# Moving the start of a ring of weight slots from 192 to 0 bytes past a multiple of 512

## The chip, the cores and the metric

One core of one Trainium2 chip runs the program. The metric is the time of one execution on the device in microseconds (us); lower is better.

## What is computed

A trunk of two encoder layers on 256 tokens of width 1,024, all in float32. Cut to what matters here:

```python
for l in range(2):
    h = rms_norm(x, attn_norm_w[l])
    proj = h @ w_in[l]                                  # 1024 x 2444
    x = x + concat([y_a, y_b, y_c], -1) @ w_out[l]      # three mixers read proj; 1024 x 1024
    h = rms_norm(x, ffn_norm_w[l])
    x = x + hierarchical_moe(h, ...)                    # 32 experts, each token goes to 2
return rms_norm(x, final_norm_w)
# one expert: (silu(t @ w_gate) * (t @ w_up) * weight) @ w_down
#             1024 x 512          1024 x 512           512 x 1024
```

An expert's three matrices are 2 MB each, so the 64 experts of the two layers are some 403 MB that must come out of HBM once. The other weights of the two layers are some 28 MB.

## The kernel before, in words

**The ring.** All large weights pass through one tile, `ring` (line 286): on each of the 128 partitions 11 slots of 16,384 bytes, one behind the other. Eight slots serve all the time, and three more (`late`, line 288) lie over tiles of the mixers and serve once the mixers are done with them. The list `WEIGHTS` (line 73) gives the order of the chunks: five pieces of `w_in`, two of `w_out`, then gate, up and down of each expert. `place_chunks` (line 163) gives every chunk a slot ahead of time: the one that comes free first.

**The loads.** One engine issues them all, SyncE (SP), in `load` (line 433). A chunk of an expert is one DMA of 2 MB (line 463, for two of three experts' chunks one on line 461 or 453 in the first and last expert of a layer, where they are cut in halves). Its source is contiguous: partition p gets 16,384 bytes in a row. A piece of `w_in` is cut into rows of at most 2,048 bytes, and one of `w_out` into rows of 4,096 bytes. Before a load SP waits until the chunk that held the slot has been used (`wait_freed`, line 465): for an expert's gate and up that is the end of the matmuls on line 622, for its down that of line 638. Up to ten or so loads are queued in the DMA engines ahead of need.

**The tensor engine (PE).** For each expert `gather` (line 590) picks up to 32 tokens out of `xh`, `hidden` (line 622; line 610 in the first and last expert) multiplies them with gate and up in 64 matmuls, whose moving operand is 256 columns read from two slots of the ring at once, `down` (line 638) has 32 matmuls of 256 columns from one slot, and `combine` (line 647) adds the result to the tokens. An expert with more than 32 tokens has extra passes over the same slots. In the mixers the projections (lines 710, 715, 720, 726) and the output projection (line 853) read the ring, and the transposes and attention do not.

**Where things lie.** The function `sb` (line 253) places a tile at the next free byte of a partition and rounds its size up to 64. The counter `base` (line 251) starts at 16,512. The tiles from `x` to `more` (lines 262 to 283) take 17,984 bytes, so `ring` begins at 34,496 = 67 x 512 + 192. A slot is 32 x 512 bytes, so all 11 slots begin 192 bytes past a multiple of 512 (and of 256). Everything that is placed behind the ring, or over its last three slots, counts from `base` too: the mixers' tiles, and `xh`, `Pw`, `Pb` of the experts. `x` and the small tiles that lie over it during the experts (`xg`, `actT`, `ysb`, `PwT`) begin 128 bytes past a multiple of 512. The last byte in use is 227,712, and 229,368 are to be had.

```python
251  base = [-(-nc.sbuf_base // 64) * 64]
254      size = math.prod(shape[1:]) * (2 if dt == BF16 else 4)
255      here = at[0] if at is not None else base[0]
257      (at if at is not None else base)[0] = here + -(-size // 64) * 64
283  more = sb("more", [1, 2 * NE + 1], I32)
286  ring = sb("ring", [P, RING + LATE, CHUNK])
288  late = [base[0] - (LATE - i) * CHUNK * 4 for i in range(LATE)]
456  src = (w_gate if part == "gate" else w_up)[li, n, :, :].rearrange("(p k) f -> p (k f)", k=KC)
463  sp_.dma_start(to, src).then_inc(signal, 16)
```

Of the kernel before, what the change touches and what calls it, by code (L numbers as in the profile page):

```python
# [245 lines left out]
def build_encoder(nc, x_in, cols, rows, w_in, w_out, w_router, w_gate, w_up, w_down, final_w, out):  # L246
    with ExitStack() as ctx:
# [3 lines left out]
        base = [-(-nc.sbuf_base // 64) * 64]  # L251

        def sb(name, shape, dt=F32, at=None):
            size = math.prod(shape[1:]) * (2 if dt == BF16 else 4)
            here = at[0] if at is not None else base[0]
            t = nc.alloc_sbuf_tensor_at(name, shape, dt, offset=here)
            (at if at is not None else base)[0] = here + -(-size // 64) * 64
            return t
# [24 lines left out]
        more = sb("more", [1, 2 * NE + 1], I32)  # L283


        ring = sb("ring", [P, RING + LATE, CHUNK])

        late = [base[0] - (LATE - i) * CHUNK * 4 for i in range(LATE)]
# [1302 lines left out]
```

## Time and profile before

| what | value |
|---|---|
| time, median of 3 runs | 1198.58 us (1197.28 to 1199.71) |
| the profiled execution's own time | 1195.88 us |
| its span, first to last instruction | 1194.2 us |
| instructions in it | 26,453 |
| PE / DVE / ACT / POOL busy | 78% / 30% / 17% / 1% of the span |
| moved by DMA | 436.17 MB, 365 GB/s over the span |
| granted clock of PE, mean | 0.904 |

The span is what the rows below are measured in; the execution's own time has 1.7 us more. PE is the matmul side of the tensor engine and PEld its weight loads; DVE, ACT and POOL are the vector, scalar and GpSimd engines, SP the queue that issues the loads. A stretch is given in us from the span's start.

### The profile page before, as it was taken

The page shows a single profiled execution, that of the slowest core. Times are in us where ns is not written, and L with a number is a line of the kernel's source. Part 1 is how long each engine was busy: PE and PEld are TensorE (multiplying, and loading weights), DVE is VectorE, ACT ScalarE, POOL GpSimd, SP SyncE. Part 2 cuts the span into 40 slices and gives each one's busy share as a digit, 9 for nine tenths or more (in the row PEclk, how much of TensorE's full clock was granted, in tenths as well). Part 3 has the DMA queues.
Part 4 walks back from the last instruction along what each step waited for, and adds up shares of the span by engine and source line. Part 5 has one row for each costly group of instructions (what it writes and reads, how often), then busy time and mean ns, then how long its engine had stood idle before and what let it go on. Part 6 is the DMA issues. An engine that isn't in the chain of part 4 may idle for free.

```text
span 1194.2 us, 26453 instructions
## 1 busy us (share of the span) xinstructions
PE 933.3 (78%) x11004; PEld 593.6 (50%) x11004; DVE 353.7 (30%) x1161; ACT 203.0 (17%) x600; POOL 8.0 (1%) x24
## 2 busy tenths in 40 slices
PE   7999989667668786796799998986667666665854
PEld 6887755334334443453388777443334333333532
DVE  4656352111112222132155654321111111111213
ACT  2366211000001010010024652110000000000001
POOL 2000000000000000000000000000000000000000
PEclk9998989888789998998899999898787888888988
DMA  9853389999999999999997235899999999999995
GB/s 328 313 234 142 109 337 426 426 426 426 426 425 423 426 426 425 401 423 428 409 374 312 82 131 232 349 424 426 427 426 426 427 426 426 428 423 427 425 425 215
DMA packets 50633, 436.17 MB, mean 365 GB/s; under 512 B 9408, under 2 KB 13760, under 8 KB 24640
## 3 DMA queue, kind: packets, MB, share of 16 engines
q1 hardware_dynamic: 50496, 434.26, 87.8%
q8 instruction: 96, 1.57, 0.5%
q14 instruction: 41, 0.34, 0.1%
HBM read 433.20 MB, written 1.05 MB: 364 GB/s over the span
## 4 chain that ended last, share of the span: by engine, by line
PE 48%; DMA 36%; issue 5%; DVE 5%; SPq 3%; DVEq 2%; ACT 1%; another core or an unknown queue 0%; ACTq 0%
DMA ring<-in_w_up 32%; PE ps L622 14%; PE ps L710 7%; PE ps L638 5%; PE ps L853 5%; DMA ring<-in_w_down 3%; PE ps L647 3%; PE ps L590 3%; PE ps L726 2%; SPq L461 1%; PE ps L610 1%; PE ps L715 1%; SPq L463 1%; DMA ring<-in_w_in 1%; PE ps L822 1%
## 5 line engine op out<-in xcount | busy, mean ns | idle before, releaser
L622 PE MATMUL ps<-ring,xg 128*32 128x256 f32 x4352 | 319.8, 457 | 174.5 <-DMA ring<-in_w_up 166.6
L622 PEld LDWEIGHTS ps<-ring,xg 128*32 128x32 f32 x4352 | 173.0, 131 | 304.5 <-issue 245.2
L1203 DVE SCALAR_TENSOR_TENSOR th<-th,ps 128x128 f32<-128x128 f32 x72 | 20.7, 288 | 592.3 <-ACT th L975 592.3
L638 PE MATMUL ps<-ring,actT 128*32 128x256 f32 x2304 | 139.5, 382 | 14.2 <-issue 12.9
L975 ACT ACTIVATE th<-ps 128x128 f32<-128x128 f32 x72 | 20.0, 278 | 514.9 <-PE ps L622 480.1
L638 PEld LDWEIGHTS ps<-ring,actT 128*32 128x32 f32 x2304 | 68.9, 109 | 75.6 <-DVE actT L1207 22.6
L590 PE MATMUL ps<-xh,Pb 128*32 128x256 f32 x1152 | 80.7, 397 | 24.5 <-issue 21.3
L710 PE MATMUL ps<-hT,ring 128*128 128x256 f32 x416 | 93.3, 381 | 1.3 <-ACT hT L1012 0.8
L710 PEld LDWEIGHTS ps<-hT,ring 128*128 128x128 f32 x416 | 78.0, 190 | 14.6 <-issue 4.0
L647 PE MATMUL ps<-ysb,PwT 32*128 32x256 f32 x992 | 71.5, 402 | 0.0
L590 PEld LDWEIGHTS ps<-xh,Pb 128*32 128x32 f32 x1152 | 39.4, 113 | 49.1 <-issue 26.0
L979 ACT ACTIVATE ysb<-ps 128x256 f32<-128x256 f32 x64 | 24.6, 384 | 224.4 <-PE ps L638 224.4
L853 PE MATMUL ps<-ring,hT 128*128 128x256 f32 x256 | 57.3, 381 | 2.0 <-DVE hT L1425 2.0
L647 PEld LDWEIGHTS ps<-ysb,PwT 32*128 32x128 f32 x992 | 45.2, 186 | 27.4 <-issue 25.9
L853 PEld LDWEIGHTS ps<-ring,hT 128*128 128x128 f32 x256 | 47.9, 190 | 8.5 <-DVE hT L1425 2.4
L1213 DVE STREAM_TRANSPOSE xg<-ps 128x256 f32<-128x256 f32 x72 | 29.8, 414 | 38.7 <-PE ps L590 38.7
L1190 DVE TENSOR_TENSOR Pw<-Pb,W 128x256 f32<-128x256 f32 x72 | 30.6, 425 | 6.7
L597 PE MATMUL ps<-ident,Pw 128*128 128x128 f32 x144 | 32.3, 306 | 0.0
L1215 DVE TENSOR_TENSOR xg<-xg,fnw 128x256 f32<-128x256 f32 x72 | 30.6, 425 | 5.4
L1075 ACT ACTIVATE pbuf<-pbuf,low 128x256 f32<-128x256 f32 x56 | 28.0, 500 | 22.0 <-DVE low L1386 20.4
L1207 DVE STREAM_TRANSPOSE actT<-th 128x128 f32<-128x128 f32 x72 | 29.3, 407 | 6.0 <-issue 0.8
L597 PEld LDWEIGHTS ps<-ident,Pw 128*128 128x128 f32 x144 | 14.7, 143 | 30.8 <-DVE Pw L1190 16.5
(259 smaller groups left out, 690.0 us busy)
## 6 DMA issues: line engine op xcount, KB each, us to landing
ring<-in_w_down SPq DMA_DIRECT2D x62, 2048.0 KB, 41.0
ring<-in_w_gate SPq DMA_DIRECT2D x60, 2048.0 KB, 45.0
ring<-in_w_up SPq DMA_DIRECT2D x60, 2048.0 KB, 46.5
ring<-in_w_in SPq DMA_DIRECT2D x6, 2048.0 KB, 16.5
ring<-in_w_out SPq DMA_DIRECT2D x4, 2048.0 KB, 19.6
ring<-in_w_gate SPq DMA_DIRECT2D x8, 1024.0 KB, 30.0
ring<-in_w_up SPq DMA_DIRECT2D x8, 1024.0 KB, 31.7
ring<-in_w_in SPq DMA_DIRECT2D x6, 1024.0 KB, 16.4
```

Source lines behind the costliest of these rows:

```text
L590: last = mm(b_prep[j * SLOTS:(j + 1) * SLOTS, 0:DQ], picks[:, t, :], xh[:, t, j * DQ:(j + 1) * DQ], start=(t == 0), stop=(t == TT - 1))
L597: last = tr(b_places[:, t * P:(t + 1) * P], weighted[:, t, :], ident[:, :])
L622: last = mm(b_gate[j * SLOTS:(j + 1) * SLOTS, 0:2 * GQ], tokens[:, k, :], ring[:, low:high + 1:high - low, o:o + GQ], start=(k == 0), stop ...
L638: last = mm(b_y[j * SLOTS:(j + 1) * SLOTS, 0:DQ], actT[:, c * SLOTS:(c + 1) * SLOTS], ring[:, slot, o:o + DQ], start=(c == 0), stop=(c == ...
L647: last = mm(ps[j][:, t * DQ:(t + 1) * DQ], places_[r, t, :], y[r, :], start=False, stop=False, skip_group_check=True)
L710: last = mm(bank[:, 0:SEQ], lhs, hT[:, k, :], start=(k == 0), stop=(k == KC - 1))
L853: last = mm(bank[:, t * DQ:(t + 1) * DQ], mixT[:, c, t * P:(t + 1) * P], w_half[c // OUT_ROWS][:, c % OUT_ROWS, j * DQ:(j + 1) * DQ], star ...
L1075: last = A(pb[:, t, :], pb[:, t, :], ACT.Exp, bias=low[:, u, t:t + 1], scale=-1.0, accum_out=den[:, u, t:t + 1])
L1190: return v.tensor_tensor(weighted[:, :, :].rearrange("p t (j s) -> p t j s", j=NQ), picks[:, :, :].unsqueeze(2).broadcast_to(four), W[:, : ...
L1207: v.transpose(actT[:, :].rearrange("p (c s) -> p c s", c=FC), th[:, :].rearrange("p (q c) -> p c q", c=FC)).then_inc(S["actT_ready"], 1)
L1213: v.transpose(to[:, :, :], b_prep[:, 0:DQ].rearrange("p (q k) -> p k q", k=KC))
L1215: v.tensor_tensor(to[:, :, :], to[:, :, :], fnw[:, :].unsqueeze(2).broadcast_to([P, KC, SLOTS]), ALU.mult).then_inc(S["xg_ready"], 1)
```

## The change

One line is added ahead of the ring's placement. It rounds the counter up to the next multiple of 512, from 34,496 to 34,816.

```diff
--- before.py
+++ after.py
@@ -283,6 +283,7 @@
         more = sb("more", [1, 2 * NE + 1], I32)
 
 
+        base[0] = -(-base[0] // 512) * 512
         ring = sb("ring", [P, RING + LATE, CHUNK])
 
         late = [base[0] - (LATE - i) * CHUNK * 4 for i in range(LATE)]
```

So the ring, and with it every tile that is placed behind it or over its last slots, lies 320 bytes further on. The tiles from `x` to `more` stay. No instruction, no wait and no order changes; the operands' addresses do.

## Rows read from the trace of the kernel before

**Rows 1.** The page: busy time, and the span in 40 slices.
```profile
PE 933.3 (78%) x11004; PEld 593.6 (50%) x11004; DVE 353.7 (30%) x1161; ACT 203.0 (17%) x600; POOL 8.0 (1%) x24
...
GB/s 328 313 234 142 109 337 426 426 426 426 426 425 423 426 426 425 401 423 428 409 374 312 82 131 232 349 424 426 427 426 426 427 426 426 428 423 427 425 425 215
```
**Rows 2.** The page: the chain that ended last, by engine.
```profile
PE 48%; DMA 36%; issue 5%; DVE 5%; SPq 3%; DVEq 2%; ACT 1%; another core or an unknown queue 0%; ACTq 0%
```
**Rows 3.** Windows of stretches: window, its us, busy per engine, PE clock, DMA share, GB/s.
```profile
165.00:319.00 154.00, 116.00 (x1652) 64.01 (x1644) 31.12 (x91) 13.38 (x40) 0.00 (x0) 0.87 0.99 417
319.00:490.00 171.00, 133.13 (x2077) 72.59 (x2080) 38.44 (x112) 16.32 (x48) 0.00 (x0) 0.95 1.01 425
490.00:495.00 5.00, 5.00 (x92) 2.71 (x88) 0.56 (x2) 0.28 (x1) 0.00 (x0) 1.00 0.70 292
495.00:590.00 95.00, 73.87 (x1130) 41.69 (x1130) 20.32 (x60) 8.72 (x26) 0.00 (x0) 0.91 1.01 423
756.00:1180.00 424.00, 298.30 (x4178) 166.68 (x4176) 76.97 (x225) 32.52 (x98) 0.00 (x0) 0.86 1.00 421
```
**Rows 4.** Waits of 760 to 1180 us: total us, times, longest.
```profile
PE ps L622 <- DMA ring<-in_w_up: 112.4, 23, 7.6
```
**Rows 5.** The chain in order of time, 200 to 340 us: start, us, what.
```profile
210.59 49.59 DMA ring<-in_w_up
...
270.63 48.64 DMA ring<-in_w_up
...
319.41 5.97 PE ps L622 x64
```
**Rows 6.** SP's own waits, 440 to 500 us.
```profile
SPq L463 <- PE ps L622: 56.7, 4, 34.0
```
**Rows 7.** PE's groups, 319 to 490 us: busy us, mean ns, idle before.
```profile
L622 PE MATMUL ps<-ring,xg 128*32 128x256 f32 x1024 | 62.7, 397 | 8.9 <-DVE xg L1215 4.4 <-DMA ring<-in_w_up 4.1 <-issue 0.4
L638 PE MATMUL ps<-ring,actT 128*32 128x256 f32 x512 | 30.9, 382 | 11.3 <-issue 11.2
```
**Rows 8.** The DMA view of 606 to 618 us.
```profile
DMA packets 2289, 4.65 MB, mean 388 GB/s; under 512 B 38, under 2 KB 38, under 8 KB 2288
```
**Rows 9.** The DMA view of 845 to 1085 us.
```profile
DMA packets 7029, 102.29 MB, mean 426 GB/s; under 512 B 782, under 2 KB 782, under 8 KB 782
```
**Rows 10.** Single lines over the whole span: durations ns min/median/max.
```profile
L622 PE MATMUL ps<-ring,xg x4352: 376/379/636, 172.0 to 1165.4; 128*32 128x256 f32 x198
L638 PE MATMUL ps<-ring,actT x2304: 376/379/403, 169.8 to 1181.0; 128*32 128x256 f32 x192
L590 PE MATMUL ps<-xh,Pb x1152: 379/379/637, 159.1 to 1166.3; 128*32 128x256 f32 x192
L877 PE MATMUL ps<-x,ident x32: 379/379/463, 151.1 to 743.0; 128*128 128x256 f32 x32
```
**Rows 11.** PE's groups that read the ring, 0 to 160 us.
```profile
L710 PE MATMUL ps<-hT,ring 128*128 128x256 f32 x208 | 46.6, 381 | 0.5 <-DMA ring<-in_w_in 0.5
L853 PE MATMUL ps<-ring,hT 128*128 128x256 f32 x128 | 28.6, 381 | 1.0 <-DVE hT L1425 1.0
L726 PE MATMUL ps<-hT,ring 128*128 128x256 f32 x48 | 11.1, 383 | 0.0
L715 PE MATMUL ps<-ring,hT 128*128 128x268 f32 x32 | 7.6, 389 | 0.0
```

## The prediction

> **What bounds the kernel now.** I read the page first. PE is busy for 78% of the span, more than any other engine, so by this row alone one would call it the bound. The slices say otherwise: in 25 of the 40 the DMA engines move 423 to 428 GB/s, a rate that stands as still as a ceiling does [rows 1]. These are the two stages of the experts. The chain that ended last is 36% DMA and 48% PE, so the two share the path [rows 2], and the question is in which stretches a faster or slower transfer moves the end. The windows answer it, read together with who waits for whom.
>
> In layer 1, from 756 us to the last landing near 1180 us, the DMA share is 1.00 and PE is busy for 298 of 424 us [rows 3]; PE waited 23 times, 112.4 us in all, for a chunk of up weights [rows 4]. Nothing interrupts the transfers there, and the last chunk is used as soon as it lands. All 424 us go by the rate of the DMA engines.
>
> Layer 0 has three parts. From 165 to 319 us the DMA engines are full again (0.99), and the chain runs over two landings of 49 us each [rows 3, 5]. From 319 to 490 us they are full as well, but PE hardly waits for them: 4.1 us before line 622, and that is the wait which ends at 319.41 [rows 5, 7]. Here some experts need extra passes, and PE is behind. At the end of it SP waits 34.0 us for one expert to give its slots back [rows 6], the queue of loads runs dry, and the share falls to 0.70 for 5 us [rows 3]. This hole, some 1.5 us of idle transfer, separates what comes before: a faster DMA in 319 to 490 us makes the hole wider and the end no earlier. From 495 to 590 us the transfers are full and decide again. The path that goes by the rate is 154 + 95 + 424 = 673 us. So 1% of the rate is 6.7 us.
>
> **The change, part by part.** It removes no instruction and adds none. No wait, no semaphore, no issue on SP or POOL's queue is added or moved, and slots are given out as before. By the tiles' sizes the ring begins at 34,496 bytes and then at 34,816, so the line does move something: 320 bytes. What can change is the price of three things that carry an address.
>
> First, the writes of the DMAs into the slots. A 2 MB chunk is 128 rows of 16,384 bytes, and 16 engines at 426 GB/s take 16,384 x 16 / 426 = 615 ns for each [rows 9]; of the 7,029 packets there 782 are under 512 bytes and carry next to nothing. From 606 to 618 us nearly all packets are the 2,048-byte rows of w_in: 2,251 packets for 4.65 MB, at 388 GB/s [rows 8]. One takes 2,048 x 16 / 388 = 84.5 ns. The two give a slope: (615.4 - 84.5) / 14,336 = 0.0370 ns per byte, which is 432 GB/s, and a fixed 84.5 - 75.8 = 8.7 ns per packet. A start off a boundary is paid once per packet, so it can't cost more than this fixed part, and if it cost something for every 256 or 512 bytes it would sit in the slope, where a full slot then pays at most what separates 432 from the engines' own unknown ceiling. Upper bound of the gain: 8.7 / 615.4 = 1.4% of 673 us, 9.5 us. Lower bound: the aligned start is worse. The nearest row is the lowest slice of the full stretches, 423 against 426 [rows 1], which is 0.7%, a loss of 4.7 us. I take nothing. Packets of 2 KB and of 16 KB both start 192 bytes past a multiple of 512 and differ by a plain fixed part, and such a part is what every packet has for being set up; the rows hold no sign that some of it is the ragged start. No view has a large transfer to an address that is a multiple of 512, so this stays the main unknown.
>
> Second, PE's reads. Lines 622 and 638 read the ring at 192 past a multiple, line 590 reads xh at the same, line 877 reads x at 128 past. All four have a median of 379 ns [rows 10]. From 128 to 192 the start makes no difference; I take none for 0 either, with 3 ns (the step between 376 and 379) as the bound to both sides, and cost it in the third rival.
>
> Third, the tiles behind the ring that DVE and ACT use. They keep their multiple of 64. DVE is busy for 30% and ACT for 17% of the span [rows 1], so a few ns on an operation hide beside PE and DMA in the experts. I cost them at zero; if this cover were gone, in the mixers' chain of small steps, I have no row for a difference.
>
> The sum is 0. Against the profiled execution's own 1195.88 us (span 1194.2 and 1.7 around it) the changed kernel is at 1195.9. The median of the runs is 2.7 us above that execution, and the forecast stands against the median: 1198.6 us. Within 0.2% (2.4 us) is about what a measurement of this kernel can't tell from no change. That is 0.36% of the rate in the 673 us, or 2.2 ns of 615.
>
> **The rivals.** (a) **The ragged start costs time in every packet.** Then the 8.7 ns are partly or wholly its price. For it: the rate does stay below the slope's 432 GB/s. Against: a fixed part is there for short packets anyway, and if the start took all 8.7 ns there would be none left for setting up a packet. All of it gives 1198.6 - 9.5 = 1189.1 us; half gives 1193.9. The place to look is 756 to 1180 us.
>
> The Trainium skill has a rule for just this, on the page "DMA: Bandwidth & Descriptors", section "How a descriptor splits into AXI transactions": a transaction begins on a multiple of 256 bytes, and a descriptor that starts off one begins at the boundary below and pays beats of 32 bytes for what it does not use. By that rule 192 bytes are 6 beats on top of 512, 1.2%, and an estimate by it is a gain of 7.9 us, 1190.7 us. The section words it for reads, and here the shifted side is the written one; no row here shows which holds.
>
> (b) **The line does nothing**, since the ring already began on a multiple, or since a later rounding undoes it. The sizes speak against that, but its time is that of the forecast, 1198.6 us, and it could be told apart only by the addresses.
>
> (c) **PE's reads get slower**, because moving operand, stationary operand and landing rows now share a phase of the 512 bytes. In the DMA-bound stretches this hides: PE is idle for 126 of 424 us [rows 3]. It decides where PE is the path: in 319 to 490 us, with 1,024 + 512 matmuls on the ring [rows 7], and in the two mixers, with 208 + 128 + 48 + 32 = 416 each [rows 11]. That is 2,368 matmuls; at 3 ns each they cost 7.1 us, 1205.7 us, and from 1 ns each the kernel is measurably slower. Against it: 379 ns at two different phases [rows 10].
>
> **How the numbers follow.** No effect, with (b) in it: 0.64. Rival (a), anywhere between 2.4 and 9.5 us: 0.22. Rival (c) 0.08, and a DMA rate that falls towards 423: 0.06. So faster 0.22, same 0.64, slower 0.14. The range goes down to 1192.0, which takes in gains of up to two thirds of the fixed part (some 0.13 of the 0.22), and up to 1202.5, which takes in most of the loss at 423 GB/s and the first half of (c), some 0.07. With the 0.64 that is a little over 8 in 10.
>
> **What would show it.** Right: the full slices after read 425 to 427 again, the PE waits in layer 1 sum to some 112 us, lines 622 and 638 keep 379 ns. Rival (a): those windows read 428 to 432 GB/s, the waits for up weights shrink by about the gain of layer 1, the hole near 490 us gets wider and the last landing comes before 1177 us. Rival (c): medians over 379 on lines 622, 638, 710, and the stretch from 319 to 490 us gets longer while the rate stands. The forecast is wrong in its main step if packets of 16,384 bytes take over 2.2 ns more or less than 615.

## The result, and the profile after

| | before | after |
|---|---|---|
| time, median of 5 runs | 1198.58 us | 1192.36 us (1191.05 to 1193.9) |
| ratio of the runs, 95% interval | | 0.995 (0.9933 to 0.9967) |
| profiled execution's own time | 1195.88 us | 1192.36 us |
| its span | 1194.2 us | 1190.5 us |
| instructions | 26,453 | 26,453 |

The changed kernel is faster by 0.5%, 6.2 us by the medians and between 4.0 and 8.0 us by the interval. "No effect" was the forecast, so the forecast was wrong, and rival (a), that the ragged start costs time, came true with about half of the fixed part. (A start is called ragged where it lies off a multiple of 256 bytes; e2 and e3 below give that boundary.) All lines of the program are one further down, so line 622 of before is line 623 here.

The page of the changed kernel, busy time and slices, against [rows 1]:

```profile
PE 934.8 (79%) x11004; PEld 593.6 (50%) x11004; DVE 353.6 (30%) x1161; ACT 203.0 (17%) x600; POOL 8.0 (1%) x24
...
GB/s 339 344 194 143 107 341 427 430 430 430 429 427 428 429 429 427 396 428 429 415 396 273 83 131 211 355 427 430 429 430 430 429 430 428 430 430 429 429 425 209
```

The busy times are the same to within 1.5 us, with the same numbers of instructions. What changed is the last row: of the 25 slices that stood at 423 to 428, 20 now stand at 428 to 430. The same stretches by windows (window, its us, busy time per engine, PE clock, DMA share, GB/s), against [rows 3]; the last stretch is cut 4 us earlier, since the transfers end earlier. (For that reason its last number says little: up to 1176 us the kernel before moves 424 GB/s as well. The clean comparison comes below, from 845 to 1085 us.)

```profile
165.00:319.00 154.00, 116.01 (x1668) 64.69 (x1664) 31.10 (x91) 13.38 (x40) 0.00 (x0) 0.88 1.00 421
319.00:490.00 171.00, 134.60 (x2097) 73.28 (x2093) 38.45 (x112) 16.32 (x48) 0.00 (x0) 0.94 1.00 427
490.00:495.00 5.00, 5.00 (x92) 2.95 (x88) 1.75 (x5) 0.28 (x1) 0.00 (x0) 1.00 0.73 279
495.00:590.00 95.00, 74.53 (x1126) 40.70 (x1120) 19.11 (x56) 8.72 (x26) 0.00 (x0) 0.89 1.01 426
756.00:1176.00 420.00, 298.23 (x4156) 166.12 (x4152) 76.46 (x224) 32.05 (x96) 0.00 (x0) 0.85 1.00 424
```

PE's own reads of the ring cost the same as before. The single lines, against [rows 10] (durations ns min/median/max):

```profile
L623 PE MATMUL ps<-ring,xg x4352: 376/379/637, 171.8 to 1161.1; 128*32 128x256 f32 x198
L639 PE MATMUL ps<-ring,actT x2304: 376/379/403, 169.6 to 1177.4; 128*32 128x256 f32 x192
L591 PE MATMUL ps<-xh,Pb x1152: 376/379/636, 158.9 to 1162.0; 128*32 128x256 f32 x192
```

The medians are 379 ns at a start of 0 as they were at 192. With that rival (c), slower reads by PE, is out.

How much a row (one contiguous piece of a transfer, a packet in the views) gained is best read from bytes in a fixed time. The DMA view of the changed kernel, 845 to 1085 us, is the counterpart of [rows 9], and 603 to 612 us that of [rows 8]. (At 606 to 618 us the changed kernel is already at the 4,096-byte rows of w_out, so that window can't be compared.)

```profile
DMA packets 7077, 103.07 MB, mean 429 GB/s; under 512 B 782, under 2 KB 782, under 8 KB 782
```
```profile
DMA packets 1816, 3.67 MB, mean 408 GB/s; under 512 B 32, under 2 KB 32, under 8 KB 1815
```

In 240 us 102.29 MB became 103.07 MB, 0.76% more. With 16 engines a row of 16,384 bytes takes 16,384 x 16 bytes x 240 us / 103.07 MB = 610.4 ns, where it took 615.1 ns: 4.7 ns less. A row of 2,048 bytes takes 2,048 x 16 / 408 = 80.3 ns where it took 84.5 ns: 4.2 ns less. A row eight times as long saves about the same, so the price is paid about once per row. Whether at its start or at its end no run tells: the rows of 2,048 and 16,384 bytes are multiples of 256 long, so where the start is ragged the end is too.

These are averages. The trace also records how long each single packet took. In 845 to 1085 us, 6,231 of the 6,287 rows of 16,384 bytes took 611 or 612 ns after the change. Before it only 938 of 6,237 did; 3,513 took 613 to 617 ns and 1,745 took 618 to 625 ns. The means of all are 613.7 and 617.9 ns, 4.2 ns apart; for the rows of 2,048 bytes, from 560 to 640 us, they are 85.8 and 89.5 ns. So the ragged start is not one fixed sum: one row in seven pays nothing that shows and more than a quarter pays 7 ns or more. Which rows these are was not looked into.

### The profile page after: what moved, and what is told of

Same layout as the page of the kernel before. It is cut to its first block, busy times and chain, and to the rows that moved or that the text cites. A ratio compares the mean times of both kernels' runs of the same rounds, so it can differ in the third digit from the quotient of the medians.

```text
span 1190.5 us, 26453 instructions
## 1 busy us (share of the span) xinstructions
PE 934.8 (79%) x11004; PEld 593.6 (50%) x11004; DVE 353.6 (30%) x1161; ACT 203.0 (17%) x600; POOL 8.0 (1%) x24
## 4 chain that ended last, share of the span: by engine, by line
PE 48%; DMA 37%; DVE 5%; issue 5%; SPq 2%; DVEq 2%; ACT 2%; ACTq 0%
DMA ring<-in_w_up 36%; PE ps L623 14%; PE ps L711 7%; PE ps L639 6%; PE ps L854 5%; PE ps L648 3%; PE ps L591 3%; PE ps L727 2%; PE ps L611 2%; SPq L462 1%; PE ps L716 1%; DMA ring<-in_w_in 1%; SPq L464 1%; PE ps L823 1%; PE ps L773 1%
## 5 line engine op out<-in xcount | busy, mean ns | idle before, releaser
L623 PE MATMUL ps<-ring,xg 128*32 128x256 f32 x4352 | 319.9, 459 | 167.6 <-DMA ring<-in_w_up 162.8
L611 PE MATMUL ps<-ring,xg 128*32 128x256 f32 x256 | 22.8, 526 | 9.6 <-DMA ring<-in_w_up 7.2
```

Of the source, the lines that this page charges most:

```text
L611: last = mm(b_gate[j * SLOTS:(j + 1) * SLOTS, 0:2 * GQ], tokens[:, half * HALF + k, :], both[:, :, o:o + GQ], start=(half + k == 0), stop= ...
L623: last = mm(b_gate[j * SLOTS:(j + 1) * SLOTS, 0:2 * GQ], tokens[:, k, :], ring[:, low:high + 1:high - low, o:o + GQ], start=(k == 0), stop ...
```

## The experiments

The theory after the result, **A**: when the DMA engines are full, a row that is written to a start off some boundary pays a few ns about once, on average. Rival **B**: the gain comes from the tiles that moved along with the ring. Open were the boundary, whether the price follows the distance from it, whether it is paid once per row (A1) or along it (A2), and whether the read side pays too. Every kernel was timed beside the kernel before on the same chip. The rows shown for each are the window of 845 to 1085 us, with the rate as the last column.

**e1, the tiles alone.** The ring stays where it was and what lies behind it moves:

```diff
         xpad = sb("xpad", [P, CC, PAD], at=m)
+        m[0] += 320
...
-        m2 = [base[0]]
+        m2 = [base[0] + 320]
```

> The ring stays 192 bytes past a multiple of 512; only the tiles behind it (the mixers' small tiles, xh, Pw, Pb and the routing tiles) move on by 320 bytes. Theory A (the gain is in the DMA writes into the slots): 1198.6 us as before, full stretches at 426 GB/s. Theory B (the gain is in what the engines read and write in the moved tiles): 1192 us, still at 426 GB/s.

1198.52 us, ratio 0.9993 (0.998 to 1.0006). Without the ring's own move nothing is gained. The edit leaves out the mixers' tiles that lie over the ring's last three slots (`hT` and `xc`, for instance), which the change moves too; e4 and e10 below move those as well and gain nothing. So B falls.

```profile
845.00:1085.00 240.00, 158.68 (x2080) 87.54 (x2080) 38.21 (x112) 15.98 (x48) 0.00 (x0) 0.82 1.01 426
```

**e2, e3, e4 and e10, the boundary.** The changed kernel with one more line, which puts the ring at 256, 128, 64 and 32 bytes past a multiple of 512:

```diff
         base[0] = -(-base[0] // 512) * 512
+        base[0] -= 256
```

(+= 128, += 64 and += 32 in the three others.)

> The ring begins 256 bytes past a multiple of 512. Theory A with a boundary of 256 bytes: 1192 us and 429 GB/s in the full stretches, the gain kept. Theory A with a boundary of 512 bytes: 1198 us and 426 GB/s. Theory B says nothing firm; between the two.

> The ring begins 128 bytes past a multiple of 512. Theory A with a boundary of 128 bytes: 1192 us, 429 GB/s. With a boundary of 256 or 512 bytes: back to 1198 us and 426 GB/s. If the price follows the bytes that lie between the boundary below and the start, it is 4 beats of 32 bytes in place of 6, a third of the loss gone: 1196.5 us.

> The ring begins 64 bytes past a multiple of 512. A flat price for any start off a boundary of 128 bytes or more: 1198 us and 426 GB/s, as before. A price that follows the bytes below the start (2 beats of 32 bytes in place of 6): 1194.5 us, 428 GB/s.

> The ring begins 32 bytes past a multiple of 512. If the price is flat for every start off a multiple of 256 bytes: 1198.6 us and 426 GB/s, as at 64 and 192. If starts off a multiple of 64 bytes cost more than that: under 425 GB/s and over 1201 us. If a distance of one beat of 32 bytes is too little to pay for: 1192 us.

| start past a multiple of 512 | median, us | ratio to before, interval | MB in 845 to 1085 us | GB/s |
|---|---|---|---|---|
| 0 (the change) | 1192.36 | 0.995 (0.9933 to 0.9967) | 103.07 | 429 |
| 256 | 1192.28 | 0.9939 (0.9922 to 0.9955) | 103.03 | 429 |
| 128 | 1197.81 | 0.9979 (0.9967 to 0.999) | 102.39 | 427 |
| 64 | 1198.52 | 0.9999 (0.9987 to 1.0012) | 102.35 | 426 |
| 32 | 1200.11 | 1.0005 (0.9992 to 1.0017) | 102.15 | 426 |
| 192 (before) | 1198.58 | 1 | 102.29 | 426 |

The ratio is the one to compare by, since the medians come from several chips. The windows of e2, e3, e4 and e10:

```profile
845.00:1085.00 240.00, 159.93 (x2092) 89.06 (x2096) 38.24 (x112) 16.00 (x48) 0.00 (x0) 0.82 1.01 429
```
```profile
845.00:1085.00 240.00, 157.95 (x2080) 88.04 (x2080) 38.26 (x112) 16.01 (x48) 0.00 (x0) 0.83 1.01 427
```
```profile
845.00:1085.00 240.00, 159.10 (x2080) 88.36 (x2080) 38.25 (x112) 16.02 (x48) 0.00 (x0) 0.83 1.01 426
```
```profile
845.00:1085.00 240.00, 160.57 (x2090) 88.64 (x2082) 38.42 (x113) 16.33 (x49) 0.00 (x0) 0.82 1.01 426
```

The boundary is 256 bytes; the 512 of the change is more than is needed. The price does not follow the bytes below the start: 32 and 64 cost what 192 costs, where a price in proportion would have taken a sixth and a third of it. At 128 the time is 0.2% under before, which e3 by itself could not tell from a price in proportion (1196.5 us was its figure, and 0.9979 of 1198.58 is 1196.1). The bytes tell against that: 102.39 MB is 0.1% over the 102.29 at 192, a seventh of the gain and not a third. In the record of single packets 2,502 of 6,245 rows took at most 612 ns there, more than the 938 of before. Why is not settled.

**e9, the same place within 256 bytes, elsewhere.** The change with `base[0] += 512` behind it.

> The ring begins on a multiple of 512 again, but 512 bytes further on than in the changed kernel. If only the start's place within 256 bytes counts: 1192.4 us and 429 GB/s in the full stretches, as the changed kernel. If it is the distance from the tiles ahead of the ring or the place in the memory as a whole: another time, up to 1198.6 us.

1191.93 us, ratio 0.9944 (0.9928 to 0.996), 429 GB/s. So the distance from the tiles ahead shows no part in it, and the gain comes back in a second, differently placed program.

```profile
845.00:1085.00 240.00, 161.69 (x2116) 90.18 (x2120) 38.27 (x112) 15.98 (x48) 0.00 (x0) 0.83 1.01 429
```

**e5 and e6, twice as many rows.** Each chunk of an expert is loaded by two DMAs with rows of 8,192 bytes, once with the ring as before and once as changed:

```diff
+                if part in ("gate", "up", "down") and TRANSFERS[li, part, n] == 2:
+                    half = CHUNK // 2
+                    sp_.dma_start(to[:, 0:half], src[:, 0:half]).then_inc(signal, 16)
+                    to, src = to[:, half:], src[:, half:]
                 sp_.dma_start(to, src).then_inc(signal, 16)
```

(`TRANSFERS` counts two for them.)

> Ring as before, 192 bytes past a multiple of 256, but every expert chunk is loaded as two DMAs with rows of 8,192 bytes. Theory A1 (the ragged start is paid once per row): each 16,384 bytes now pay the whole fixed part of 8.7 ns once more, 1.4% of the 673 us that go by the rate: 1208 us, 420 GB/s in the full stretches. Theory A2 (it is paid along the whole row, for every 256 bytes): the ragged part doesn't double, 1203 us.

> The same two DMAs per chunk with the ring at a multiple of 512. Both theories: only the set-up part (16,384-byte rows at 429 GB/s are 611 ns, 2,048-byte rows at 413 are 79.3 ns, so 3.4 ns are fixed) is paid once more: 1196 us, 427 GB/s. What tells A1 from A2 is the distance to the run with 192: 12 us by A1 (twice the 6 us of 16,384-byte rows), 6 us by A2.

At 192: 1211.2 us, ratio 1.0109 (1.0093 to 1.0125). At 0: 1200.08 us, ratio 1.0003 (0.9992 to 1.0015). They lie 1.06% apart, 12.7 us by the ratios, twice the 0.5% (6.2 us) of the long rows. That points to A1, but the times alone would not carry it: with twice the loads SP's queue is 16% and 15% of the chain in place of 3% and 2%, and the hole near 490 us is smaller (a DMA share of 0.99 and 0.96 from 490 to 500 us in place of 0.87), so the path is not quite the old one. The rates carry it. The DMA views of 845 to 1085 us, first at 192, then at 0:

```profile
DMA packets 13813, 100.77 MB, mean 420 GB/s; under 512 B 1530, under 2 KB 1530, under 8 KB 1530
```
```profile
DMA packets 14012, 102.19 MB, mean 426 GB/s; under 512 B 1555, under 2 KB 1555, under 8 KB 1555
```

100.77 MB in 240 us are 312.2 ns for a row of 8,192 bytes, 102.19 MB are 307.8 ns: 4.4 ns between them. With 4.7 ns at 16,384 bytes and 4.2 ns at 2,048 the price of the start is much the same for three lengths of row. Under A2 it would have been halved for the half rows. Both kernels missed their figures by some 3 us: the first was expected at 1208 us, the second at 1196 us. The second's set-up part was taken as 3.4 ns, from the window of 606 to 618 us, which holds other rows as told above. Two rows of 8,192 bytes take 615.6 ns against 610.4 ns for one of 16,384, so it is 5.2 ns. Over the 673 us those 1.8 ns are 2 us; the rest, and the first kernel's miss at the very 420 GB/s that were expected, stay open.

**e7 and e8, the read side.** The change, and then the kernel before, with each expert chunk read 192 bytes further on in HBM:

```diff
-                    src = w_down[li, n, :, :].rearrange("(p c) d -> p (c d)", c=FC)
+                    src = rows_of(w_down, li, n)
...
+            def rows_of(w, li, n):
+                size = D * FF
+                at = (li * NE + n) * size + (OFF if (li, n) != (DEPTH - 1, NE - 1) else 0)
+                return w.rearrange("l e a b -> (l e a b)")[at:at + size].rearrange("(p m) -> p m", p=P)
```

(`OFF` is 48 elements; gate and up alike. Nearly all experts now get weights that are not their own, so the two kernels compute something else.)

> Ring at a multiple of 512, but each expert chunk is read from 192 bytes further on in HBM (so the weights are not the expert's own; the last expert of layer 1 is left as it was). If the rule that a read which starts off 256 bytes pays the 6 beats below its start holds here: 1.2% of the rate, 424 GB/s and 1200 us. If only the written side matters: 1192.4 us, 429 GB/s. If it matters that both sides have the same phase: 1198 us.

> Ring 192 bytes past a multiple of 512 as before, and each expert chunk read from 192 bytes further on in HBM (the weights are again not the expert's own, but for the last expert of layer 1). If only the written side matters: 1198.6 us and 426 GB/s. If both sides having the same phase is what helps: 1192 us. If read and written side each pay: 1205 us.

Ring at 0: 1210.2 us, ratio 1.0094 (1.0078 to 1.0109). Ring at 192: 1217.32 us, ratio 1.0155 (1.0137 to 1.0172). Both times lie over all that was expected, by 10 and 12 us over the highest figures, those for a ragged read that costs time. By the times alone one would say that the read side pays. The traces say why. With other weights other tokens reach the experts of layer 1 and more of these need an extra pass: 11,264 matmuls in place of 11,004. The page's first row of e7, and then the windows of e7 and of e8:

```profile
PE 942.7 (78%) x11264; PEld 596.9 (49%) x11264; DVE 358.8 (30%) x1175; ACT 204.9 (17%) x606; POOL 8.0 (1%) x24
```
```profile
200.00:319.00 119.00, 79.22 (x1090) 44.27 (x1090) 21.07 (x62) 8.71 (x26) 0.00 (x0) 0.85 1.01 429
845.00:1085.00 240.00, 164.28 (x2238) 90.91 (x2242) 40.68 (x119) 17.04 (x51) 0.00 (x0) 0.83 1.01 429
```
```profile
200.00:319.00 119.00, 80.72 (x1094) 44.90 (x1090) 21.15 (x62) 8.71 (x26) 0.00 (x0) 0.85 1.01 426
845.00:1085.00 240.00, 161.87 (x2210) 89.15 (x2210) 40.64 (x119) 17.19 (x52) 0.00 (x0) 0.83 1.01 426
```

PE's timeline shows where the time went. Just before the last expert e7 is 0.5 us behind the changed kernel (first row after, second e7). Then its last expert needs an extra pass with nothing beside it (third row, a line that has 32 matmuls at a time in the changed kernel), and its last matmuls start at 1196.68 us where those of the changed kernel start at 1178.31.

```profile
1163.35 1.93 PE L639 MATMUL ps<-ring,actT 128*32 128x256 f32 x32
```
```profile
1163.84 1.93 PE L645 MATMUL ps<-ring,actT 128*32 128x256 f32 x32
1179.05 4.76 PE L617 MATMUL ps<-ring,xg 128*32 128x256 f32 x64 [0.42 <-DVE xg L1222]
```

The rate is 429 GB/s with the written side on a boundary and 426 without, whatever the read side does. The two kernels have the same matmuls and differ by 1.0155 / 1.0094, 0.6%, which is the effect of the written side again. Moving the read by 192 bytes costs nothing that the rate shows, and the same phase on both sides does not help. One thing is taken and not shown: that the weights begin on a multiple of 256 bytes in HBM, so that e7's reads are the ragged ones.

## Why the prediction was wrong

**What bounds the kernel** held. Three stretches go by the rate and one doesn't. In the one from 319 to 490 us PE is behind, and SP's issue after the long wait for line 622 marks its end. Below are SP's issue before, then a landing from the chain of the changed kernel, then SP's issue after. The landing, at 268.18 + 49.32 = 317.50 us, answers to that at 270.63 + 48.64 = 319.27 in [rows 5]:

```profile
494.05 0.33 SPq L463 DMA_DIRECT2D ring<-in_w_down  x1
```
```profile
268.18 49.32 DMA ring<-in_w_up
```
```profile
492.40 0.33 SPq L464 DMA_DIRECT2D ring<-in_w_down  x1
```

From the landing to that issue it is 174.8 us before and 174.9 us after: nothing was gained there, although the transfers were faster, and the 1.7 us that were ahead were gained before it. The hole got a little wider, as the prediction had it for a faster rate. Windows of 470 to 500 us, before and after; against 426 and 429 GB/s they lack 1.6 and 2.2 us of full transfer:

```profile
470.00:500.00 30.00, 23.47 (x374) 12.85 (x375) 6.49 (x20) 2.82 (x9) 0.00 (x0) 0.99 0.96 403
```
```profile
470.00:500.00 30.00, 24.90 (x416) 14.06 (x412) 6.41 (x19) 2.71 (x8) 0.00 (x0) 0.99 0.95 398
```

In layer 1 PE's waits for up weights went from 112.4 us [rows 4] to 108.3 us (760 to 1180 us). So 0.76% of the 673 us, 5.1 us, is what the path's working gives once the rate is known. The measured 6.2 us, with its interval of 4.0 to 8.0, agrees; the spans of the two profiles lie 3.7 us apart.

**The step that failed** is the price of the writes: "I take nothing", on the ground that a fixed part of 8.7 ns per packet "is what every packet has for being set up". The fixed part itself was read rightly: by e5 a second row in the same 16,384 bytes costs 2 x 312.2 - 615.1 = 9.3 ns. With the ragged start gone it is some 4 to 5 ns: a slope of (610.4 - 80.3) / 14,336 = 0.0370 ns per byte, as before, leaves 80.3 - 75.7 = 4.6 ns for a short row, and by e6 it is 5.2 ns. So about half of it was set-up and half was the start. The prediction took it as a sign that the two kinds of rows "differ by a plain fixed part". But a straight line goes through any two lengths, so two could not show even that; and a fixed part speaks as much for a ragged start paid once as for set-up, since both rows started at 192. The rows were neutral between forecast and rival (a), and the text took them for one of the two. Rival (a)'s "half of it", 1193.9 us, is 1.5 us from what was measured, and the measured time is inside the stated range, 0.4 us from its lower end. That doesn't bear the forecast out, since the range reached so far down only to take in part of rival (a).

**Rival (a)** had 0.22 and the right place to look. Its signs came: 428 to 430 GB/s in 20 of the 25 full slices, a wider hole, shorter waits. The last landing was to come before 1177 us, and it did: from 1175 to 1178 us 243 GB/s were still moved before, and 3 GB/s after.

The up weights of the last expert's back half were used 4.3 us earlier, from 1171.01 us in place of 1175.35. A part of these 4.3 us went back at once. The timeline of PE and the window of those 32 matmuls, before and after:

```profile
1175.35 1.93 PE L610 MATMUL ps<-ring,xg 128*32 128x256 f32 x32 [2.92 <-DMA ring<-in_w_up]
1175.35:1177.28 1.93, 1.93 (x36) 1.00 (x36) 0.00 (x0) 0.00 (x0) 0.00 (x0) 1.00 0.57 238
```
```profile
1171.01 3.30 PE L611 MATMUL ps<-ring,xg 128*32 128x256 f32 x32 [2.81 <-DMA ring<-in_w_up]
1171.01:1174.31 3.30, 3.30 (x36) 1.46 (x36) 0.00 (x0) 0.00 (x0) 0.00 (x0) 0.57 0.49 204
```

The same 32 matmuls took 3.30 us in place of 1.93 us after a wait of much the same length, and the span's end moved by 3.7 us. In this execution the granted clock averaged 0.57 there, so mostly its lower level (1.2 GHz), against 1.00 before; that it has anything to do with the change was not tried.

**The rule that the prediction cites.** Rows show a boundary of 256 bytes (e2 against e3). The Trainium skill names that boundary on "DMA: Bandwidth & Descriptors", section "How a descriptor splits into AXI transactions", and there the trace agrees. It does not agree on the side or the size. The section words the price for reads, in beats of 32 bytes for what lies below the start; e7 reads from 192 bytes further on, by the assumption above 192 past a boundary, at 429 GB/s and pays nothing. On the written side starts at 32, 64 and 192 pay much alike. By the rule's six beats the estimate was 7.9 us, near the measured 6.2 us, but e4 shows that this nearness isn't the rule at work: by two beats it would have kept only a third of the loss, and it kept all of it.

**Rival (b)**, that the line does nothing, is excluded, since the rate moved. **Rival (c)** is excluded by the 379 ns. The tiles that DVE and ACT use cost nothing that the time shows, as taken (e1 for those behind the ring).

## What to carry to other kernels

Where the DMA engines are full for most of the time, start every large destination in the on-chip memory on a multiple of 256 bytes. It costs up to 255 bytes of a partition and gave 0.5% here with rows of 16 KB, and 1.1% with rows of 8 KB; the price is some 4.5 ns per row on average. When a cost is read as the fixed part of a fit, ask which of its causes all the fitted rows share; the fit can't tell these apart, and a second placement can. Look at the single packets as well as at their mean: here the mean hid rows that paid nothing and rows that paid double. In an experiment that changes data, count the instructions before the times are compared.

## What was not expected of the hardware

- A write that starts 32 bytes past a multiple of 256 costs as much as one that starts 192 past it (both 426 GB/s against 429), and one at 128 hardly less (102.39 MB in 240 us against 102.29 at 192 and 103.07 at 0).
- The price is spread over the rows: with aligned starts 99% of the rows of 16,384 bytes take 611 or 612 ns, with starts at 192 15% do, 56% take 613 to 617 ns and 28% take 618 to 625 ns.
- Reads from HBM that start 192 bytes further on run at the full 429 GB/s (e7), so of the two starts at least one is off a multiple of 256 at full rate.
- Halving the rows costs 5.2 ns per 16,384 bytes even with aligned starts (615.6 against 610.4 ns), 0.5% of the whole kernel's time (1.0003 against 0.995).
